# A second place for the short sequences' states, and three projections moved into an earlier chunk loop

**Trace summary.** The page is one execution under the profiler, slowest core; times in us unless marked ns, Lnnn a source line. Parts: engine busy times, 40 slices in busy tenths (PEclk is TensorE's granted clock), DMA queues, the critical chain, the costliest instruction groups (busy, mean ns, idle before and its releaser), DMA issues.

```text
span 3354.9 us, 49389 instructions
## 1 busy us (share of the span) xinstructions
PE 3246.8 (97%) x19169; PEld 3070.9 (92%) x19169; DVE 1536.6 (46%) x2720; ACT 906.5 (27%) x1574; POOL 1016.2 (30%) x890
## 2 busy tenths in 40 slices
PE   7999999999999998899999999999979999999998
PEld 7994999999999988698998989899868999999997
DVE  3007262233222259366675856657574322223334
ACT  4226131111111123332433333333322111111112
POOL 5124252232222233323232232323343222223220
PEclk9999999999999999899999999999989999999999
DMA  3110111111111111011201111121101111111111
GB/s 121 38 38 18 38 45 38 44 44 44 44 44 44 44 39 38 20 47 46 64 27 53 41 39 54 39 64 34 46 27 38 44 44 44 44 44 43 44 41 57
DMA packets 224651, 147.69 MB, mean 44 GB/s; under 512 B 6659, under 2 KB 206435, under 8 KB 224481
## 3 DMA queue, kind: packets, MB, share of 16 engines
q1 hardware_dynamic: 224344, 145.90, 14.9%
q10 hardware_dynamic: 176, 0.02, 0.0%
HBM read 131.18 MB, written 15.44 MB: 44 GB/s over the span
## 4 chain that ended last, share of the span: by engine, by line
PE 87%; DVE 7%; issue 2%; POOL 2%; DMA 1%; ACT 1%; POOLq 0%; DVEq 0%; ACTq 0%; SPq 0%
PE bank L607 73%; PE bank L598 3%; PE bank L1017 2%; PE bank L1022 1%; DVE arena L1657 1%; PE bank L1023 1%; DMA arena<-in_state_ssm 1%; PE bank L993 1%; PE bank L1060 1%; PE bank L1054 1%; PE bank L756 1%; PE bank L766 1%; PE bank L767 1%; DMA out_ss_s<-arena 1%; DVE arena L1682 1%
## 5 line engine op out<-in xcount | busy, mean ns | idle before, releaser
L607 PE MATMUL bank<-xhi,whi 128*128 128x368 f32 x3840 | 1286.2, 335 | 18.1 <-DVE arena L1956 4.6
L607 PE MATMUL bank<-xlo,whi 128*128 128x368 f32 x3840 | 1273.8, 332 | 0.0
L607 PE MATMUL bank<-xhi,wlo 128*128 128x368 f32 x3840 | 1270.5, 331 | 0.0
L2084 POOL TENSOR_TENSOR wlo<-stage,whi 128x1024 fp32r<-128x1024 f32 x192 | 466.3, 2429 | 1439.6 <-ACT whi L1171 1439.5
L607 PEld LDWEIGHTS bank<-xhi,whi 128*128 128x128 f32 x3840 | 726.8, 189 | 31.4 <-issue 19.0
L607 PEld LDWEIGHTS bank<-xlo,whi 128*128 128x128 f32 x3840 | 725.7, 189 | 3.6 <-issue 0.6
L607 PEld LDWEIGHTS bank<-xhi,wlo 128*128 128x128 f32 x3840 | 725.9, 189 | 0.0
L607 PE MATMUL bank<-ahi,whi 128*128 128x368 f32 x1440 | 495.5, 344 | 9.8 <-DVE h L1941 5.6
L607 PE MATMUL bank<-alo,whi 128*128 128x368 f32 x1440 | 477.6, 332 | 0.0
L607 PE MATMUL bank<-ahi,wlo 128*128 128x368 f32 x1440 | 477.3, 331 | 0.0
L1171 ACT ACTIVATE whi<-stage 128x1024 fp32r<-128x1024 f32 x220 | 231.0, 1050 | 631.3 <-PE bank L607 631.3
(11 more groups left out here) (222 smaller groups left out, 3054.6 us busy)
## 6 DMA issues: line engine op xcount, KB each, us to landing
stage<-in_ssd_w_in SPq DMA_DIRECT2D x48, 512.0 KB, 4.0
stage<-in_ffn_w_gate SPq DMA_DIRECT2D x44, 512.0 KB, 3.9
stage<-in_ffn_w_up SPq DMA_DIRECT2D x44, 512.0 KB, 3.8
stage<-in_ffn_w_down SPq DMA_DIRECT2D x44, 512.0 KB, 3.6
stage<-in_cf_w_pw SPq DMA_DIRECT2D x24, 512.0 KB, 4.0
arena<-in_state_ssm SPq DMA_DIRECT2D x16, 512.0 KB, 4.8
out_ss_s<-arena SPq DMA_DIRECT2D x16, 512.0 KB, 3.2
stage<-in_ssd_w_out SPq DMA_DIRECT2D x16, 512.0 KB, 3.7
```

What stands on the lines that cost most here:

```text
L607: mm = pe.matmul(bank[b][:, 0:TC], w[:, slot, w0:w0 + P], x[:, k, cs], start=n == 0, stop=n == 3 * len(offs) - 1)
L2084: pool.tensor_tensor(wlo[:, slot, :], stage[:, slot, :], whi[:, slot, :].bitcast(F32), ALU.subtract)\
```

**Old kernel.**

| | us |
|---|---|
| median of 3 runs | 3351.65 (3351.43 to 3352.9) |
| the profiled execution: its own time | 3356.73 |
| its span | 3354.9 |
| PE busy in the span | 3246.8 (97%) |
| DVE, POOL, ACT busy | 1536.6, 1016.2, 906.5 |

**Reference program.**

```python
zxbcdt = h @ w_in
z = zxbcdt[..., :D_INNER]                          # gate, 2048 columns
xbc = zxbcdt[..., D_INNER:D_INNER + CONV_DIM]      # x, B, C: 2048 + 1024 + 1024
...
xh = jnp.concatenate([conv_hist.astype(xbc.dtype), xbc], axis=1)
xbc = jax.nn.silu(causal_dwconv(xh, conv_w, conv_b))       # 4 taps
...
y_seg, state = ssd_scan(xs[:, s:e], dt[:, s:e], A, Bm[:, s:e], Cm[:, s:e], state, math.gcd(e - s, CHUNK))
...
v = y * jax.nn.silu(z.astype(jnp.float32))
v = v.reshape(bt, L, N_GROUPS, D_INNER // N_GROUPS)
v = v * lax.rsqrt(jnp.mean(v * v, axis=-1, keepdims=True) + EPS)
out = v.astype(h.dtype) @ w_out
```

**Modification.**

- **States.** Half 1 of a group's states gets its own place: the 1024 columns of `raw` that hold prompt rows. SP loads it as soon as the C tile has left `raw`; store and load of the two halves no longer follow one another. The next group's first `raw_in` waits for the stores.
- **First group, gates.** The last third of the first gate tile (`proj(4, False, [2])`) no longer stands in the chunk loop but behind `s1(0)`, as in the other groups; the weights of the next unit are split there too, on ACT and POOL.
- **First group, chunk loop.** It takes the two other held-back gate thirds and then the three thirds of the second group's `proj(0)`, 12 matmuls behind each of the ten chunks. DVE's `raw_in(1, 0, c)` and POOL's `old_rows(1, 0)` move with them.
- **Second group.** Starts at `proj(1)`; the normalisation of the first group's values stands one projection later (`norm_at`).

```diff
+        rt0 = DB * (SH + DL) + SH
+        state_b = [state_p, raw[:, rt0:rt0 + DB * DS].rearrange("p (b n) -> p b n", b=DB)]
...
-        GATES_BEHIND = ((2, 1, 1), (4, 0, 2), (6, 1, 2))
+        BEHIND = ((2, "z", 1), (4, "z", 2), (6, "x", 0), (8, "x", 1), (10, "x", 2))
+        def norm_at(g, j):
+            return j - 1 if g == 1 else j
...  SP
-                sp.dma_start(state_p, s_in[ds(2 * g, 1)].rearrange("a p b n -> (a p) b n")).then_inc(st_in, 16)
+                sp.dma_start(state_b[0], s_in[ds(2 * g, 1)].rearrange("a p b n -> (a p) b n")).then_inc(st_in[0], 16)
+                sp.wait_ge(r_conv, 4 * g + 4)
+                sp.dma_start(state_b[1], s_in[ds(2 * g + 1, 1)].rearrange("a p b n -> (a p) b n")).then_inc(st_in[1], 16)
...
-                    if j == 0:
-                        sp.wait_ge(st_out, 32 * g + 16)
-                        sp.dma_start(state_p, s_in[ds(2 * g + 1, 1)].rearrange("a p b n -> (a p) b n")).then_inc(st_in, 16)
...  PE
-                    for j in range(4):
+                    for j in range(1 if g == 1 else 0, 4):
                         proj(j, True)
...
-                    pe.wait_ge(st_in, 32 * g + 16 * j + 16)
+                    pe.wait_ge(st_in[j], 16 * g + 16)
...
+                def half_behind(tile, c, half):
+                    if tile == "x" and c == 0 and not half:
+                        unit_ready(u + 6)
                     if not half:
+                        pe.wait_ge(z_mul, c + 1 if tile == "z" else c + 4)
+                    dense(c, 1 if tile == "z" else 0, FULL, xhi, xlo, c, range(4 * half, 4 * half + 4))
                 s1(0)
-                if not first:
-                    proj(4, False, [2])
+                proj(4, False, [2])
...  ACT
-                if not first:
-                    z_acc(0, [2])
+                z_acc(0, [2])
                 keep_states(0)
...  DVE
+                if c == 0:
                     dve.wait_ge(r_ready, 4 * g + j + 1)
+                    if j == 0:
+                        wait(dve, st_out, 32 * g)
...
+                        for c1, tile, cc in BEHIND:
+                            if c == c1 and tile == "z":
+                                z_in(g, 1, [cc], first)
+                            elif c == c1:
+                                raw_in(1, 0, cc, False)
...  POOL
                 for j in range(2):
-                    if not first:
-                        if j == 0:
-                            pool.wait_ge(w_lo, u + 8)
+                    if j == 0:
+                        pool.wait_ge(w_lo, u + 8)
+                    if not first or j == 0:
                         split(u + j + 6, j)
...
+                if first:
+                    old_rows(1, 0)
...
-                    if first and c in (7, 9):
-                        split(u + (c == 9) + 6, int(c == 9))
+                    if first and c == 8:
+                        split(u + 7, 1)
```

More of the change, by code:

```diff
@@ L1102, in group @@
                     else:
-                        for c1, j, cc in GATES_BEHIND:
+                        for c1, tile, cc in BEHIND:
                             if c in (c1 - 1, c1):
-                                gate_half(j, cc, c - c1 + 1)
+                                half_behind(tile, cc, c - c1 + 1)
                     if c + 2 < CH:
@@ L1458, in z_acc @@
                     if cs[-1] == NC - 1:
-                        split(u + j + 6, j, xa + (17 + j if first else 12 + 3 * j + 3))
+                        split(u + j + 6, j, xa + 12 + 3 * j + 3)
                 def keep_states(j):
@@ L1498, in group @@
                     if first:
-                        for n, (c1, j, cc) in enumerate(GATES_BEHIND):
-                            if c == c1 + 2:
-                                z_acc(j, [cc], 4 + n)
+                        for c1, tile, cc in BEHIND:
+                            if tile == "z" and c == c1 + 2:
+                                z_acc(1, [cc])
                     if not first and c == C_HALF + 1:
@@ L1852, in group @@
                     for c in range(NC):
+                        if g == 1 and j == 0:
+                            break
                         if first and j == 0:
@@ L1861, in group @@
                         raw_in(g, j, c, first)
-                        if not first and j < NC and c == 1:
-                            vnorm(g - 1, j)
+                        if not first and c == 1 and 0 <= norm_at(g, j) < NC:
+                            vnorm(g - 1, norm_at(g, j))
                     if first and j == 0:
@@ L1902, in group @@
                 chunk_in(g, 0)
-                if not first:
-                    z_in(g, 0, [2], first)
+                z_in(g, 0, [2], first)
                 z_in(g, 1, [0], first)
@@ L1929, in group @@
                     else:
-                        for c1, j, cc in GATES_BEHIND:
-                            if c == c1:
-                                z_in(g, j, [cc], first)
+                        for c1, tile, cc in BEHIND:
+                            if c == c1 and tile == "z":
+                                z_in(g, 1, [cc], first)
+                            elif c == c1:
+                                raw_in(1, 0, cc, False)
                     if c:
@@ L2212, in group @@
                 for j in range(4):
[L2214 to L2219, removed]
+                    if g != 1 or j:
+                        old_rows(g, j)
                     if j == 0:
@@ L2272, in group, with old_rows @@
                     split(u + 9, 1)
+            def old_rows(g, j):
+                wait(pool, r_conv, 4 * g + j)
+                tile = (2 * g, 2 * g + 1, 2 * NG + g, 3 * NG + g)[j]
+                rsm = raw[:, 0:DB * (SH + DL)].rearrange("p (b r) -> p b r", b=DB)
+                apart(pool)
+                pool.tensor_copy(rsm[:, :, 0:SH], chist[:, ds(tile, 1), :].rearrange("p a (b r) -> p (a b) r", b=DB))\
+                    .then_inc(r_ready, 1)
             def vadd(g, c):
```

52 lines of the change are left out of this document (24 added, 28 removed).

**Outcome.** Run time went down by 0.85%.

| | us |
|---|---|
| before, median of 4 runs beside it | 3351.54 (3350.86 to 3352.90) |
| after, median of 4 runs | 3323.05 (3318.43 to 3328.59) |
| ratio | 0.9915, interval 0.9897 to 0.9933 |
| the profiled execution: its own time, its span | 3320.04, 3318.2 |

The change is faster by 28.5 us (22 to 35 by the interval). The prediction was 3324.1, in a range of 3316.5 to 3329.5. The number came out; one of its reasons did not, as the stretches show.

The account below looks back on a forecast made before the run. PE bounds the kernel (87% of the wait chain), gaining only from its waits or lowered clock. Half rate: 8.2 + 2.7 + 14.9 + 2.2 - 0.4 = 27.6 us, giving 3324.1 after 5.1 us to the median; range 3316.5 to 3329.5.

Parts of the forecast that it names:

- Place 1: First group's states, 1343.50 to the first L1017: 8.2 us saved at half rate, 12.6 at full rate.
- rival 1: First group's states: the clock stays at 2.4 GHz through them, giving 3318.1 us; chance 33%.
- Place 2: First group's chunk loop: 49.8 or 48.2 us against 52.55, so 2.7 or 4.3 saved; added dense work costs nothing.
- half-rate figure: Chunk loop with the clock down: first chunk costs 1.6 us more, loop 49.8 us, 2.7 saved.
- Place 3: Second group's `proj(0)`, 15.23 us: gone from there except the sum of squares; 14.9 us saved.
- Places 4 and 5: Load waits in the six other groups: 2.2 us saved; new waits, mainly at the second group's start: 0.4 lost.
- Rival 2: Loop or second group's start does not take the work for nothing: 3328 us; chance 15%.
- signs of being wrong: PE waits inside chunks 7 to 10, for weights ahead of second group's `proj(2)`, or ahead of L1080 in groups 1 to 7.
- Rivals 3 and 4: Output weights late in groups 1 to 7: 3352 us or more, 2%; second load still waited for: 3351, 1%.

Follow-up runs that it names:

- the profile with the added wait: Changed kernel plus one wait making POOL's second low part of the last feed-forward weights wait until DVE has scaled h; ratio 0.9908, median 3323.61 us.
- its version with the added wait: Kernel before plus one wait making POOL's second low part of the last feed-forward weights wait until DVE has scaled h; ratio 0.9996, median 3351.33 us.
- loop alone: Against the kernel before: only the moved gate third, fuller loop and second group's start, with one buffer for both state halves; ratio 0.9962, median 3340.38 us.

**Why the prediction was right, and where it was not.**

**Place 1, the order of waits: right.** The gate third covers the wait ahead of L1085; the second load has long landed; PE waits 0.87 us for DVE's add (worked out: 0.9) and 1.17 for ACT. Half 1's L1060 came at 1361.56, worked out at 1360.3, and 1.3 us of that is the later start.

**Place 1, the clock: wrong.** The step that failed is "I take half rate; once down, nothing in this work raised it before". In two of four profiles it never went down here, in the other two it was back at 1.00 at L1066, within the states; in one of them it fell again in the first chunk, as it did in the profile with the added wait. I had read "nothing raised it" from one profile, and there from a stretch behind a wait of 8 us. Behind such a wait the clock stayed at 0.50 through the states in five of six profiles (three of the kernel before and its version with the added wait, two of loop alone), but in the sixth, the second of the kernel before, the same work raised it. Behind the waits of 0.87 and 1.17 us it stayed down in none of six. So the step failed twice: one profile did not show what this kernel does every time, and the short waits never brought the long stay. What decides whether and for how long the clock falls the runs do not show. The states took 24.7 to 26.4 us against 29.4 by the forecast (1372.6 less 1343.16) and 25.0 by rival 1. The Trainium skill, page "TensorE: Matmul & The Clock Gate", section "HAM oscillation — how this bites in real kernels", puts the lower clock down to long waits. By that the clock would have stayed up, as it did in two profiles of the changed kernel; the three others, where it fell behind waits of 0.87 and 1.17 us, do not agree.

**Place 2: the pattern right, its size that of full rate.** 48.13 to 48.15 us against 48.2 worked out, ten chunks, with one wait of 0.27 us in the last; 49.77 where the first chunk ran slowly, against 49.8. The half-rate figure in the sum was an error of place 1's kind, not of the loop.

**Place 3:** 14.5 us, worked out 14.9. **Places 4 and 5** together: 2.0 us, worked out 1.8; loop alone, without the second place for the states, has a rest of 1007.12 us from the second group's start against 1004.50, so the loads are worth 2.6. The only new wait of PE behind the first group is 0.17 us for DVE ahead of L1085 in the second group.

**The rivals.** Against the first profile of the kernel before, two of the four profiles are rival 1 (clock up, 33.6 us): 33.7 and 33.8. The first profile, with the clock down for a short while, has 32.2, and the one with it down twice has 30.7, midway to the forecast's 27.6. Rival 2 did not occur at a size that counts: no wait over 0.3 us in the loop, none at the second group's start. Two of the signs of being wrong came, at 0.27 us (DVE, chunk 10) and 0.17 us (ahead of L1085). Rivals 3 and 4 did not: nobody waited for states, and the stretch of the six later groups has lost its load waits and gained none.

**Why 3324.1 came out all the same.** By these profiles the sum was 3 to 6 us too small. The four executions of the result lie between 3318.43 and 3328.59, so their median of 3323.05 cannot tell 27.6 us from 31.5; all 16 executions of the changed kernel have a median of 3321.5. That the forecast came within 1.1 us is luck in that measure. The step from the profiled execution to the median was unsound as well: I took 5.1 us off both sides, as a property of that one execution. But the end stretch is 896.4 or 900.5 us in the kernel before and 894.7 or 900.8 in the changed kernel; the first profile before has the long one and the first after the short one, which is 5.8 of the 36.7 us between their spans. The start of the states was later in the changed kernel in most profiles; whether by chance stays open, as does what else moves the executions by up to 10 us.

**What to carry to other kernels.**

How long a lowered clock lasts is not to be read from one profile, nor from behind a wait of another length: behind the same 8 us wait it stayed down through the states in five profiles and came back within them in a sixth, and behind two waits of about 1 us it never stayed down. Here a second buffer for a store and load chain paid twice, in the wait and in the clock behind it, and work moved into a loop whose chunks waited cost nothing. Before a sum is set against a median, the stretches that the change does not touch want a second profile: their own variation can be as large as a term.

**What the runs showed of the hardware.**

- The same two waits (0.87 and 1.17 us) left the clock at 1.00 in two profiles of one kernel and lowered it in two others, for 16 matmuls (3.46 and 3.63 us instead of 1.96); it was back at the four matmuls of 64x512 behind them, with no dense work before. Behind the 8 us wait it came back there in one profile of six, and in the other five only in the first chunk.
- A DVE scaling of 128x368 from SBUF to SBUF grows from 0.41 to 2.96 us beside a POOL subtraction, an add with a PSUM operand (0.52) not at all. A PE at full rate ahead of it made that worse: POOL started 1.7 us earlier (43.5 us behind the start of the stretch against 45.2), while DVE had four scalings to start instead of two.
